# Half of the second FFN's input weights read while the last attention tile is computed

## The chip, the cores and the metric

The kernel runs on all 8 cores of one Trainium2 chip. Each core takes two of the 16 sequences (4096 tokens of 1024 channels) and runs the whole model on them in one launch; the cores exchange nothing. The metric is the device time of the slowest core in microseconds (us).

A core has five engines, each with its own queue of instructions, which it works through in order: PE (TensorE, matrix products), ACT (ScalarE), DVE (VectorE), POOL (GpSimd) and SP, which here does nothing but issue DMAs. POOL issues DMAs too. An engine waits for another, or for a DMA, on a semaphore, and everything behind the waiting instruction on its queue waits with it.

## The reference, cut to what matters

```python
h = h + gmlp_mixer(rmsnorm(h, a_norm_g[0]), ...)          # phase A
h = h + conv_ffn(rmsnorm(h, f_norm_g[0]), f_w_in[0], ...)   # phase F0
kv = rmsnorm(h, kv_norm_g) @ w_kv                           # phase B
h = h + chunk_attention(rmsnorm(h, b_norm_g[0]), k, v, b_w_q[0], b_rel_bias[0], b_w_o[0])
h = h + conv_ffn(rmsnorm(h, f_norm_g[1]), f_w_in[1], ...)   # phase F1
out = rmsnorm(h, final_norm_g)

def conv_ffn(h, w_in, conv_w, conv_b, w_down):
    a = causal_depthwise_conv(h @ w_in, conv_w) + conv_b    # w_in is (1024, 5632)
    up, gate = jnp.split(a, 2, axis=-1)
    return (jax.nn.silu(gate) * up) @ w_down                # w_down is (2816, 1024)
```

Weights arrive in float32. The gain of a norm is folded into the rows of the weight that follows it, and products are computed in bf16. `f_w_in[1]` holds 1024 x 5632 float32 numbers, 23.07 MB, and every core reads all of it.

## The kernel before, in words

There are four phases, A, F0, B and F1, and each keeps its weights in the core's SBUF as bf16. A phase starts with a barrier (`S.barrier()`), at which every engine waits for the work and the DMAs of all others. Memory is then given out anew from the same base address, so a phase overwrites the one before it.

**Loading a weight.** `load_weight` reads a float32 matrix by 128 rows (one of 8 row blocks `c`) and at most 2048 columns into a staging buffer, and an engine writes it to its bf16 place, scaled by the gain. For `f_w_in` each row block is three pieces, of 2048, 2048 and 1536 columns, so that there are 24. Pieces alternate between two paths: DMA from SP and conversion on ACT, or DMA from POOL and conversion on DVE. Phase F1 has six staging buffers, three for each path. A buffer's next DMA waits until its last piece is converted. Another barrier follows, then the tiles begin.

**Phase A does it otherwise for F0.** It reads `f_w_in0` while its own tiles run: 32 pieces of 128 x 1408, one for each tile, through two staging buffers (`pf_dma` from SP, `pf_cast` on ACT). F0 then finds its matrix in place.

**Phase B.** `phase_attn` loads Wk, Wv, Wq and Wo (16384 bytes a partition each, in this order from the base), and then goes over 32 tiles of 128 tokens. The attention of a tile (`attn`) goes over 16 heads. For head `hd` it issues `s_part(hd + 2)`, the scores of a later head (five 128x128 products on PE, then their exponentials on ACT in two instructions, 128x512 and 128x128), then `pv_part(hd)`, the product with V, then `m_part(hd + 2)`, a multiplication on DVE. After each head come background steps from a table `bg`: in the course of tile `gi` they load, normalize, transpose and project tile `gi + 1` (`u_load`, `u_norm0`, `u_norm1`, `u_T`, `u_K`, `u_Q`, `u_V`) and apply the output projection to tile `gi - 1` (`out_T`, `out_wo`). Tile 31 has no next tile, so its table holds only the output steps of tile 30. After it stand its own output steps: eight transposes, 16 products of 512 columns, two additions and a store of 512 KB. The order of all this is the order in which the Python code calls it.

**Phase F1.** After its barrier and the load of `f_w_in1` it goes over 16 tiles of 256 tokens. During the first of them it also reads `f_w_down1` in 22 pieces of 128 x 1024 through two buffers: the DMA from SP, the conversion on ACT, the next DMA of that buffer after it.

All helpers record their instructions in one place each, so a profile names the helper's line: L193 matrix products, L198 transposes, L190 ACT, L206 and L217 DVE, L109 every DMA. Nearly all SBUF tiles are parts of one buffer `big`, all PSUM tiles parts of `ps`.

Of the kernel before, what the change touches and what calls it, by code (L numbers as in the profile page):

```python
# [6 lines left out]
F32 = mybir.dt.float32  # L7
BF16 = mybir.dt.bfloat16
AF = mybir.ActivationFunctionType
# [4 lines left out]
NTOK = 4096  # L14
SEQ = 2048
DFF = 2816
# [125 lines left out]
class Builder:  # L142
# [76 lines left out]
    def MS(self, eng, ap, val, reads, writes):  # L219
        self.S.op(eng, lambda e: e.memset(ap, val), reads, writes)  # L220

    def load_weight(self, dst, src, C, N, scale, stage, Rstage, Rscale, ctr):
        PIECE = 2048
        for c in range(C):
            for n0 in range(0, N, PIECE):
                pn = min(PIECE, N - n0)
                s = ctr[0] % len(stage)
                ctr[0] += 1
                st = stage[s][:, 0:pn]
                self.S.dma("sp" if s % 2 == 0 else "pool", st, src[c * 128:(c + 1) * 128, n0:n0 + pn], Rstage[s],  # L230
                           writes=[Rstage[s]])
                o = dst[:, c, n0:n0 + pn]
                if s % 2 == 0:
                    if scale is None:
                        self.ACT(o, st, AF.Copy, [Rstage[s]], [])
                    else:
                        self.ACT(o, st, AF.Copy, [Rstage[s], Rscale], [], scale=scale[:, c:c + 1])
                else:
                    if scale is None:
                        self.CP("dve", o, st, [Rstage[s]], [])  # L240
                    else:
                        self.TS("dve", o, st, scale[:, c:c + 1], None, ALU.mult, None,
                                [Rstage[s], Rscale], [])
# [211 lines left out]
            if i + 1 < NT:  # L455
                stVN(i + 1)

    def phase_ffn(self, hin_d, hout_d, Rin, Rout, w, l, final, win_preloaded=False):
        S = self.S
        S.barrier()  # L460
        self.off = self.const_base
        Win = self.alloc([8, 2 * DFF], BF16)
        Wd = self.alloc([22, 1024], BF16)
        cw = self.alloc([44, 4], F32)
        gcol = self.alloc([8], F32)
        gfb = self.alloc([1024], F32) if final else None
        mark = self.off
        stage = [self.alloc([2048], F32) for _ in range(NSTAGE)]
        Rstage = [Res("stage%d" % i) for i in range(NSTAGE)]
        Rg = Res("gcol")  # L470
        ctr = [0]
# [4 lines left out]
            Rgf = Res("gfb")  # L476
            S.dma("sp", gfb, w["final_g"].partition_broadcast(128), Rgf, writes=[Rgf])
        if not win_preloaded:
            self.load_weight(Win, w["f_w_in%d" % l], 8, 2 * DFF, gcol, stage, Rstage, Rg, ctr)
        S.barrier()  # L480
        self.off = mark
        TT_ = 256
# [14 lines left out]
        RhnT = [Res() for _ in range(2)]  # L497
# [5 lines left out]
        Rmisc = [Res("m6"), Res("m7")]  # L503
# [122 lines left out]
                up_silu(tt, 21)  # L626
                up_prod(tt, 21)

    def phase_attn(self, hin_d, hout_d, Rin, Rout, w):
        S = self.S  # L630
        S.barrier()
        self.off = self.const_base
        Wk = self.alloc([8, 1024], BF16)
        Wv = self.alloc([8, 1024], BF16)
# [6 lines left out]
        ncb = self.alloc([16], F32)  # L641
        gkv = self.alloc([8], F32)
        gq = self.alloc([8], F32)
        Qz = [self.alloc([8, 2, 128], BF16) for _ in range(2)]
        mark = self.off
        stage = [self.alloc([2048], F32) for _ in range(4)]
        btile = self.alloc([16, 2, 128], F32)
        Rstage = [Res("stage%d" % i) for i in range(4)]
        Rg = Res("g")
        ctr = [0]  # L650
# [3 lines left out]
        for q in Qz:  # L654
            self.MS("pool", q.rearrange("p a b c -> p (a b c)"), 0.0, [], [Rz])
        S.dma("sp", gkv, w["kv_gcol"][:, :], Rg, writes=[Rg])
        Rg2 = Res("g2")
        S.dma("sp", gq, w["b_gcol"][:, :], Rg2, writes=[Rg2])
        Rbt = Res("bt")
# [23 lines left out]
        O_sb = [self.alloc([1024], BF16) for _ in range(2)]  # L683
        OT = [self.alloc([8, 128], BF16) for _ in range(2)]
        rc = [self.alloc([2], F32) for _ in range(2)]

        Rh = [Res() for _ in range(3)]
        Rxn = [Res() for _ in range(2)]
        Rst = [Res() for _ in range(2)]
        RhnT = [Res() for _ in range(2)]  # L690
# [11 lines left out]
        Rmisc = RpS  # L702
# [40 lines left out]
        def u_K(gi, hb):  # L743
            s = gi % 2
            i = gi % 16
            m = nextm()
            pm = self.bank(misc_bank[m])
            for prl in range(4):
                pr = hb * 4 + prl
                for k in range(8):  # L750
                    self.MM(pm[:, prl * 128:(prl + 1) * 128], Wk[:, k, pr * 128:(pr + 1) * 128], hnT[s][:, k, :],
                            k == 0, k == 7, [RhnT[s]], [Rmisc[m]], signal=(prl == 3 and k == 7))
            evac(KT[:, hb * 4:(hb + 1) * 4, i * 128:(i + 1) * 128], pm.rearrange("p (a b) -> p a b", a=4, b=128),
                 [Rmisc[m]], [RKT[i]])

        def u_V(gi, half):
            s = gi % 2
            i = gi % 16
            m = nextm()
            pm = self.bank(misc_bank[m])  # L760
            for k in range(8):
                self.MM(pm, hnT[s][:, k, :], Wv[:, k, half * 512:(half + 1) * 512], k == 0, k == 7,
                        [RhnT[s]], [Rmisc[m]], signal=(k == 7))
            evac(V[:, i, half * 8:(half + 1) * 8, 0:64], pm.rearrange("p (a b) -> p a b", a=8, b=64),
                 [Rmisc[m]], [RV[i]])

        def u_Q(gi, hb):
            s = gi % 2
            m = nextm()
            pm = self.bank(misc_bank[m])  # L770
            for prl in range(4):
                pr = hb * 4 + prl
                for k in range(8):
                    self.MM(pm[:, prl * 128:(prl + 1) * 128], Wq[:, k, pr * 128:(pr + 1) * 128], hnT[s][:, k, :],
                            k == 0, k == 7, [RhnT[s]], [Rmisc[m]], signal=(prl == 3 and k == 7))
            pv = pm.rearrange("p (a b) -> p a b", a=4, b=128)
            evac(Qz[s][0:64, hb * 4:(hb + 1) * 4, 0, :], pv[0:64], [Rmisc[m]], [RQz[s]])
            evac(Qz[s][64:128, hb * 4:(hb + 1) * 4, 1, :], pv[64:128], [Rmisc[m]], [RQz[s]], bump=False)
# [87 lines left out]
        def out_wo(gi, half):  # L866
            s = gi % 2
            m = nextm()
            pm = self.bank(misc_bank[m])
            for k in range(8):  # L870
                self.MM(pm, OT[s][:, k, :], Wo[:, k, half * 512:(half + 1) * 512], k == 0, k == 7,
                        [ROT[s]], [Rmisc[m]], signal=(k == 7))
            self.TT("dve", hin[gi % 3][:, half * 512:(half + 1) * 512], pm, hin[gi % 3][:, half * 512:(half + 1) * 512], ALU.add,
                    [Rmisc[m], Rh[gi % 3]], [Rh[gi % 3]])
            if half == 1:
                S.dma("pool", hout_d[gi * 128:(gi + 1) * 128, :], hin[gi % 3], Rsto[gi % 3], reads=[Rh[gi % 3]], writes=[Rout[gi]])
# [6 lines left out]
        for gi in range(NT):  # L883
            bg = bg_units(gi + 1) if gi + 1 < NT else {}
            if gi >= 1:
                bg.setdefault(0, []).insert(0, lambda g=gi - 1: out_T(g))
                bg.setdefault(1, []).append(lambda g=gi - 1: out_wo(g, 0))
                bg.setdefault(3, []).append(lambda g=gi - 1: out_wo(g, 1))
            attn(gi, bg)
        out_T(NT - 1)  # L890
        out_wo(NT - 1, 0)
# [14 lines left out]
def build_program(phases):  # L906
    nc = bass.Bass("TRN2", target_bir_lowering=False)
    es = ExitStack()
    with es:
        hin_d = nc.dram_tensor("hin", [NTOK, D], F32, kind="ExternalInput").ap()  # L910
        hout_d = nc.dram_tensor("hout", [NTOK, D], F32, kind="ExternalOutput").ap()
        B = Builder(nc, es)
        w = {}
        for ph in phases:
            for name, shape in PHASE_INPUTS[ph]:
                w[name] = B.din(name, shape)
        NT = NTOK // 128
        cur_d, cur_R = hin_d, [Res("in%d" % i) for i in range(NT)]
        for pi, ph in enumerate(phases):
            last = pi == len(phases) - 1  # L920
            if last:
                nxt_d = hout_d
            else:
                nxt_d = nc.dram_tensor("hmid%d" % pi, [NTOK, D], F32, kind="Internal").ap()
            nxt_R = [Res("h%d_%d" % (pi, i)) for i in range(NT)]
            pre = (pi + 1 < len(phases) and phases[pi + 1] == "F0")
            if ph == "A":
                B.phase_gmlp(cur_d, nxt_d, cur_R, nxt_R, w, prefetch_ffn=pre)
            elif ph == "F0":
                B.phase_ffn(cur_d, nxt_d, cur_R, nxt_R, w, 0, False, win_preloaded=(pi > 0 and phases[pi - 1] == "A"))  # L930
            elif ph == "B":
                B.phase_attn(cur_d, nxt_d, cur_R, nxt_R, w)
            elif ph == "F1":
                B.phase_ffn(cur_d, nxt_d, cur_R, nxt_R, w, 1, True)
            cur_d, cur_R = nxt_d, nxt_R
        B.S.barrier()
        with nc.Block() as block:
            B.S.replay(block)
    return nc
# [67 lines left out]
```

How the kernel before makes its waits and increments, by code:

```python
            def body(e, items=items):  # L131
                for it in items:
                    if it[0] == "wait":
                        e.wait_ge(sem[it[1]], it[2])
                    else:
                        ins = it[1](e)
                        if it[2] is not None:
                            ins.then_inc(sem[it[2]], it[3])
```

## Time and profile before

| | us |
|---|---|
| median of 2 runs | 3965.33 (3963.21 to 3967.45) |
| the profiled execution, its time | 3720.21 |
| its span, slowest core (core 0) | 3718.7 |
| spans of the eight cores | 3694.1 to 3718.7 |
| PE busy in the span | 3102.7 (83%) |
| ACT busy | 2007.0 (54%) |
| DVE busy | 2162.8 (58%) |
| bytes moved by DMA, core 0 | 242.20 MB, mean 65 GB/s |

Times inside the execution are counted from the span's start. Core 0 leaves the last attention tile and enters F1 at about 2530, and starts F1's first tile at about 2606. "Busy" is time in which an engine executes; the column in square brackets at the end of a timeline row is the idle time before it and what ended it.

### The profile page before, as it was taken

The page shows a single profiled execution, that of the slowest core. Times are in us where ns is not written, and L with a number is a line of the kernel's source. Part 1 is how long each engine was busy: PE and PEld are TensorE (multiplying, and loading weights), DVE is VectorE, ACT ScalarE, POOL GpSimd, SP SyncE. Part 2 cuts the span into 40 slices and gives each one's busy share as a digit, 9 for nine tenths or more (in the row PEclk, how much of TensorE's full clock was granted, in tenths as well). Part 3 has the DMA queues.
Part 4 walks back from the last instruction along what each step waited for, and adds up shares of the span by engine and source line. Part 5 has one row for each costly group of instructions (what it writes and reads, how often), then busy time and mean ns, then how long its engine had stood idle before and what let it go on. Part 6 is the DMA issues. An engine that isn't in the chain of part 4 may idle for free.

```text
span 3718.7 us, 85939 instructions; the slowest of 8 cores (3694.1 to 3718.7 us)
## 1 busy us (share of the span) xinstructions
PE 3102.7 (83%) x28552; PEld 2245.9 (60%) x28552; DVE 2162.8 (58%) x5049; ACT 2007.0 (54%) x3944; POOL 780.6 (21%) x1299
## 2 busy tenths in 40 slices
PE   0999969999999999358888788881699999999997
PEld 0666646767677776146666566660466666666665
DVE  1333346766767676335665565562566666666665
ACT  2555555555555554336666566662755555555553
POOL 1111112333233232300000000000233233323322
PEclk9999979999999999679999999995899999999999
DMA  6444341101010100421111111117401001110000
GB/s 180 142 150 147 133 151 45 44 27 42 29 41 30 37 34 18 153 97 36 39 44 36 38 45 36 36 36 260 159 35 36 24 35 35 35 35 24 35 24 24
DMA packets 62529, 242.20 MB, mean 65 GB/s; under 512 B 7698, under 2 KB 8978, under 8 KB 59924
## 3 DMA queue, kind: packets, MB, share of 16 engines
q1 hardware_dynamic: 37908, 143.37, 11.9%
q0 software_dynamic: 24192, 93.33, 6.8%
q8 instruction: 242, 3.96, 0.4%
q14 instruction: 187, 1.53, 0.1%
HBM read 169.57 MB, written 67.11 MB: 64 GB/s over the span
## 4 chain that ended last, share of the span: by engine, by line
PE 70%; DVE 9%; issue 7%; DMA 6%; ACT 6%; DVEq 0%; POOL 0%; SPq 0%; ACTq 0%; POOLq 0%
PE ps L193 69%; ACT big L190 6%; DVE big L213 5%; DVE big L217 3%; DMA big<-f_w_in 2%; PE ps L198 1%; DMA big<-a_w_in 1%; DVE big L202 1%; DMA big<-f_w_down 1%; DMA big<-w_kv 1%; DVE big L206 1%; DMA big<-hmid 0%; DVEq L134 0%; DMA big<-a_w_out 0%; DMA hmid<-big 0%
## 5 line engine op out<-in xcount | busy, mean ns | idle before, releaser
L193 PE MATMUL ps<-big 128*128 128x258 bf16 (+3 forms) x27264 | 3040.2, 271 | 297.7 <-DVE big L213 131.3
L193 PEld LDWEIGHTS ps<-big 128*128 128x128 bf16 x27264 | 2168.9, 99 | 1139.9 <-issue 406.7
L190 ACT ACTIVATE big<-ps,big 128x256 f32<-128x256 f32 (+3 forms) x2400 | 1176.8, 537 | 693.8 <-PE ps L193 649.3
L213 DVE SCALAR_TENSOR_TENSOR big<-ps,big 128x256 f32<-128x256 f32 x2816 | 1268.7, 480 | 369.1 <-ACT big L190 189.9
L190 ACT ACTIVATE big<-big 128x256 f32<-128x256 f32 (+4 forms) x1156 | 774.3, 685 | 614.7 <-DVE big L213 246.8
L202 POOL TENSOR_TENSOR big<-big 128x256 bf16<-128x256 f32 (+1 forms) x896 | 618.7, 691 | 1108.1 <-ACT big L190 634.6
L202 DVE TENSOR_TENSOR big<-ps,big 128x512 f32<-128x512 f32 (+1 forms) x288 | 215.9, 750 | 435.8 <-PE ps L193 435.8
L198 PE MATMUL ps<-big 128*128 128x128 bf16 x1288 | 102.4, 225 | 301.6 <-ACT big L190 233.3
L190 ACT ACTIVATE big<-ps 128x512 bf16<-128x512 f32 (+1 forms) x192 | 141.6, 737 | 341.5 <-PE ps L193 337.0
L217 DVE COPY big<-ps 128x130 f32<-128x130 f32 (+1 forms) x417 | 179.3, 442 | 206.9 <-PE ps L198 148.5
L198 PEld LDWEIGHTS ps<-big 128*128 128x128 bf16 x1288 | 84.1, 100 | 315.7 <-issue 306.5
L202 DVE TENSOR_TENSOR big<-big 128x384 bf16<-128x384 bf16 (+3 forms) x513 | 172.1, 338 | 175.1 <-ACT big L190 169.8
L209 POOL TENSOR_SCALAR big<-big 128x1 f32<-128x1 f32 x192 | 35.9, 187 | 1117.8 <-ACT big L190 1114.0
L206 DVE TENSOR_SCALAR big<-big 128x64 bf16<-128x64 f32 (+3 forms) x546 | 148.4, 320 | 170.1 <-DMA big<-f_w_in 61.3
L109 POOL DMA_DIRECT2D hmid<-big x96 | 58.0, 604 | 436.7 <-DVE big L202 428.5
L213 DVE SCALAR_TENSOR_TENSOR big<-big 128x1024 bf16<-128x1024 f32 (+1 forms) x64 | 82.0, 1281 | 91.8 <-ACT big L190 69.2
L217 DVE CAST big<-ps 128x512 bf16<-128x512 f32 (+1 forms) x128 | 88.1, 689 | 31.6 <-PE ps L193 30.1
L839 DVE RECIPROCAL big<-big 128x2 f32<-128x2 f32 x256 | 42.7, 167 | 27.1 <-DVE big L217 0.9
L190 ACT ACTIVATION_READ_ACCUMULATOR big<-big 128x1 f32 x192 | 37.5, 195 | 0.0
L109 POOL DMA_DIRECT2D hout<-big x32 | 20.1, 627 | 66.0 <-DVE big L213 66.0
L190 ACT ACT_TABLE_LOAD x4 | 5.1, 1283 | 47.1 <-DVE big L206 35.7
L220 POOL MEMSET big<- 128x16 bf16 (+3 forms) x8 | 19.1, 2405 | 12.6 <-DVE big L217 8.8
(18 smaller groups left out, 43.0 us busy)
## 6 DMA issues: line engine op xcount, KB each, us to landing
hmid<-big POOLq DMA_DIRECT2D x96, 512.0 KB, 3.8
big<-hmid SPq DMA_DIRECT2D x96, 512.0 KB, 3.4
big<-f_w_in SPq DMA_DIRECT2D x32, 704.0 KB, 4.3
big<-f_w_down SPq DMA_DIRECT2D x44, 512.0 KB, 4.2
big<-hin SPq DMA_DIRECT2D x32, 512.0 KB, 3.3
hout<-big POOLq DMA_DIRECT2D x32, 512.0 KB, 3.0
big<-f_w_in POOLq DMA_DIRECT2D x8, 1024.0 KB, 14.8
big<-f_w_in SPq DMA_DIRECT2D x8, 1024.0 KB, 14.8
```

Source lines behind the costliest of these rows:

```text
L109: fn = lambda e: e.dma_start(out=out, in_=in_)
L190: self.S.op("act", lambda e: e.activation(out=out, in_=in_, func=func, **kw), reads, writes)
L193: self.S.op("pe", lambda e: e.matmul(out, lhsT=lhsT, rhs=rhs, start=start, stop=stop), reads, writes, signal=signal)
L198: self.S.op("pe", lambda e: e.transpose(out=out, in_=in_, identity=ident), reads, writes, signal=signal)
L202: self.S.op(eng, lambda e: e.tensor_tensor(out=out, in0=in0, in1=in1, op=op), reads, writes)
L206: self.S.op(eng, lambda e: e.tensor_scalar(out=out, in0=in0, scalar1=s1, scalar2=None, op0=op0), reads, writes)
L209: self.S.op(eng, lambda e: e.tensor_scalar(out=out, in0=in0, scalar1=s1, scalar2=s2, op0=op0, op1=op1), reads, writes)
L213: self.S.op("dve", lambda e: e.scalar_tensor_tensor(out=out, in0=in0, scalar=scalar, in1=in1, op0=op0, op1=op1), reads, writes)
L217: self.S.op(eng, lambda e: e.tensor_copy(out=out, in_=in_), reads, writes)
L220: self.S.op(eng, lambda e: e.memset(ap, val), reads, writes)
L839: self.S.op("dve", lambda e_: e_.reciprocal(out=rc[ob], in_=o3[:, :, 64]), [Rosb[ob]], [Rrc[ob]])
```

## The change

Phase B gets a switch `prefetch_ffn`, set when F1 follows. With it:

- The bf16 place of F1's matrix (`Winp`) is laid over phase B's memory from the same base address. Row blocks 0 to 3 take 4 x 11264 = 45056 bytes a partition, which falls on Wk, Wv and most of Wq; Wo and all behind it stay untouched.
- In the last tile (31), whose background table is nearly empty, 16 pieces of 128 x 1408 of `f_w_in1` (row blocks 0 to 3, four each, 704 KB a piece, 11.53 MB) are read through two new staging buffers. Pieces 0 and 1 are issued ahead of the tile; after head `n` come the conversion of piece `n` on ACT and then the DMA of piece `n + 2` on SP.
- The products that read Wk, Wv and Wq name a common resource `RWdead`, and the conversions write it, so that none begins before the last product with these weights is done.
- F1's gain column is loaded at the start of phase B too.
- F1's own load starts at row block 4: 12 pieces in place of 24. It is the same two paths and six buffers.

```diff
@@ load_weight
-        for c in range(C):
+        for c in range(c0, C):
@@ phase_ffn
-            self.load_weight(Win, w["f_w_in%d" % l], 8, 2 * DFF, gcol, stage, Rstage, Rg, ctr)
+            self.load_weight(Win, w["f_w_in%d" % l], 8, 2 * DFF, gcol, stage, Rstage, Rg, ctr, c0=win_c0)
@@ phase_attn
+        self.off = self.const_base
+        Winp = self.alloc([8, 2 * DFF], BF16)
         self.off = self.const_base
         Wk = self.alloc([8, 1024], BF16)
...
+        if prefetch_ffn:
+            RgF = Res("gcolF")
+            S.dma("sp", gcolF, w["f_gcol1"][:, :], RgF, writes=[RgF])
...
+        pstage = [self.alloc([1408], F32) for _ in range(2)]
+        Rps = [Res("ps0"), Res("ps1")]
+        RWdead = Res("wkvq")
+        pieces = [(c, n0) for c in range(4) for n0 in range(0, 2 * DFF, 1408)]
+
+        def pf_dma(n):
+            c, n0 = pieces[n]
+            S.dma("sp", pstage[n % 2], w["f_w_in1"][c * 128:(c + 1) * 128, n0:n0 + 1408], Rps[n % 2],
+                  writes=[Rps[n % 2]])
+
+        def pf_cast(n):
+            c, n0 = pieces[n]
+            self.ACT(Winp[:, c, n0:n0 + 1408], pstage[n % 2], AF.Copy, [Rps[n % 2]], [RWdead], scale=gcolF[:, c:c + 1])
...
-                            k == 0, k == 7, [RhnT[s]], [Rmisc[m]], signal=(prl == 3 and k == 7))
+                            k == 0, k == 7, [RhnT[s], RWdead], [Rmisc[m]], signal=(prl == 3 and k == 7))
...
+            if prefetch_ffn and gi == NT - 1 and NT == NTOK // 128:
+                bg.setdefault(-1, []).extend([lambda: pf_dma(0), lambda: pf_dma(1)])
+                for hd_ in range(16):
+                    bg.setdefault(hd_, []).append(lambda n=hd_: pf_cast(n))
+                    if hd_ + 2 < 16:
+                        bg.setdefault(hd_, []).append(lambda n=hd_ + 2: pf_dma(n))
             attn(gi, bg)
```

The order of ACT's instructions, at the end of phase B and the start of F1 (128x512 and 128x128 from `ps` are a head's two exponentials, 128x1408 a new conversion, 128x2048 and 128x1536 those of F1's load):

```order
+L190 ACTIVATE big<-ps,big 128x512
+L190 ACTIVATE big<-ps,big 128x128
+L190 ACTIVATE big<-big 128x1408
+L190 ACTIVATE big<-ps,big 128x512
+L190 ACTIVATE big<-ps,big 128x128
+L190 ACTIVATE big<-big 128x1408 x3
 L190 ACTIVATE big<-big 128x2048
-L190 ACTIVATE big<-big 128x1536
-L190 ACTIVATE big<-big 128x2048 x2
-L190 ACTIVATE big<-big 128x1536
-L190 ACTIVATE big<-big 128x2048 x2
 L190 ACTIVATE big<-big 128x1536
```

Between the exponentials of two heads there now stands a conversion, thirteen of them ahead of the last head's exponentials and three behind; six of the twelve conversions of F1's load are gone.

The order of SP's DMAs around the end of phase B (32 loads of `hmid`, one for each attention tile, end phase B's part):

```order
 L109 DMA big<-hmid 128x1024 x32
+L109 DMA big<-f_w_in 128x1408 x16
 L109 DMA big<-f_gcol 128x8
 L109 DMA big<-f_cw 128x176
 L109 DMA big<-final_g 128x1024
 L109 DMA big<-f_w_in 128x2048
-L109 DMA big<-f_w_in 128x1536
-L109 DMA big<-f_w_in 128x2048 x2
-L109 DMA big<-f_w_in 128x1536
-L109 DMA big<-f_w_in 128x2048 x2
 L109 DMA big<-f_w_in 128x1536
```

The 16 new DMAs stand between the load of tile 31's input and F1's first DMA; no other DMA is queued between them.

## Rows read from the trace of the kernel before

**Rows 1.** The page, 40 slices of the span: PE busy, granted clock, bytes moved.
```profile
PE   0999969999999999358888788881699999999997
PEclk9999979999999999679999999995899999999999
GB/s 180 142 150 147 133 151 45 44 27 42 29 41 30 37 34 18 153 97 36 39 44 36 38 45 36 36 36 260 159 35 36 24 35 35 35 35 24 35 24 24
```

**Rows 2.** Timeline of PE: start, duration, work [idle before <-what ended it].
```profile
2495.97 0.44 PE L193 MATMUL ps<-big 128*128 128x128 bf16 x5 [0.18 <-ACT big L190]
...
2515.35 0.43 PE L193 MATMUL ps<-big 128*128 128x65 bf16 x5 [1.23 <-DVE big L202]
2517.22 1.01 PE L198 MATMUL ps<-big 128*128 128x128 bf16 x8 [1.44 <-DVE big L206]
2519.28 6.30 PE L193 MATMUL ps<-big 128*128 128x512 bf16 x16 [1.05 <-DVE big L217]
2617.69 1.01 PE L198 MATMUL ps<-big 128*128 128x128 bf16 x8 [92.10 <-ACT big L190]
```

**Rows 3.** Timeline of ACT, tile 31 and F1's load.
```profile
2495.73 2.61 ACT L190 ACTIVATE big<-ps,big 128x512 bf16<-128x512 f32 x6
2498.55 0.94 ACT L190 ACTIVATE big<-ps,big 128x512 bf16<-128x512 f32 x2 [0.21 <-PE ps L193]
2502.24 1.78 ACT L190 ACTIVATE big<-ps,big 128x512 bf16<-128x512 f32 x4 [2.75 <-PE ps L193]
2504.87 9.17 ACT L190 ACTIVATE big<-ps,big 128x512 bf16<-128x512 f32 x20 [0.84 <-PE ps L193]
2547.20 2.00 ACT L190 ACTIVATE big<-big 128x2048 bf16<-128x2048 f32 x1 [33.16 <-DMA big<-f_w_in]
...
2575.76 2.00 ACT L190 ACTIVATE big<-big 128x2048 bf16<-128x2048 f32 x1 [4.49 <-DMA big<-f_w_in]
...
2604.02 2.00 ACT L190 ACTIVATE big<-big 128x2048 bf16<-128x2048 f32 x1 [1.22 <-DMA big<-f_w_in]
```

**Rows 4.** Timeline of SP's DMA queue, 2430 to 2690.
```profile
2451.98 0.32 SPq L109 DMA_DIRECT2D big<-hmid  x1
2530.20 0.33 SPq L109 DMA_DIRECT2D big<-f_gcol  x1
...
2606.61 0.81 SPq L109 DMA_DIRECT2D big<-f_w_down  x2
...
2629.19 52.14 SPq L109 DMA_DIRECT2D big<-f_w_down  x20
```

**Rows 5.** Chain that ended last, 2499 to 2618: start, duration, what.
```profile
2526.99 3.08 DMA hmid<-big
...
2604.02 2.01 ACT big L190
```

**Rows 6.** Stretches: busy of PE, PEld, DVE, ACT, POOL, granted clock, DMA share, GB/s.
```profile
2540.00:2550.00 10.00, 0.00 (x0) 0.00 (x0) 2.57 (x2) 2.00 (x1) 1.06 (x2) 0.50 0.98 308
2560.00:2570.00 10.00, 0.00 (x0) 0.00 (x0) 1.74 (x2) 2.88 (x3) 1.05 (x2) 0.50 1.01 330
2590.00:2600.00 10.00, 0.00 (x0) 0.00 (x0) 2.57 (x2) 4.00 (x2) 0.00 (x0) 0.50 1.02 414
```

**Rows 7.** SP's queue of core 3, the same step.
```profile
2508.85 0.33 SPq L109 DMA_DIRECT2D big<-f_gcol  x1
```

**Rows 8.** DMAs of f_w_down, F1's first tile: issue to landing.
```profile
DMA to landing us min/median/max: 3.2/3.9/4.9
```

**Rows 9.** DMAs of f_w_in in phase A, pieces of 128x1408.
```profile
L109 SPq DMA_DIRECT2D big<-f_w_in x32: 327/328/1368, 75.2 to 440.5; - x32
DMA to landing us min/median/max: 4.0/4.3/9.4
```

**Rows 10.** ACT by form, phase A: count, busy, mean ns, idle before.
```profile
L190 ACT ACTIVATE big<-big 128x1408 bf16<-128x1408 f32 x31 | 45.0, 1452 | 0.0
```

More of the change, by code:

```diff
@@ L220, in MS, with load_weight @@
         self.S.op(eng, lambda e: e.memset(ap, val), reads, writes)
-    def load_weight(self, dst, src, C, N, scale, stage, Rstage, Rscale, ctr):
+    def load_weight(self, dst, src, C, N, scale, stage, Rstage, Rscale, ctr, c0=0):
         PIECE = 2048
-        for c in range(C):
+        for c in range(c0, C):
             for n0 in range(0, N, PIECE):
@@ L456, in phase_gmlp, with phase_ffn @@
                 stVN(i + 1)
-    def phase_ffn(self, hin_d, hout_d, Rin, Rout, w, l, final, win_preloaded=False):
+    def phase_ffn(self, hin_d, hout_d, Rin, Rout, w, l, final, win_preloaded=False, win_c0=0):
         S = self.S
@@ L627, in phase_ffn, with phase_attn @@
                 up_prod(tt, 21)
-    def phase_attn(self, hin_d, hout_d, Rin, Rout, w):
+    def phase_attn(self, hin_d, hout_d, Rin, Rout, w, prefetch_ffn=False):
         S = self.S
         S.barrier()
+        self.off = self.const_base
+        Winp = self.alloc([8, 2 * DFF], BF16)
         self.off = self.const_base
@@ L643, in phase_attn @@
         gq = self.alloc([8], F32)
+        gcolF = self.alloc([8], F32)
         Qz = [self.alloc([8, 2, 128], BF16) for _ in range(2)]
@@ L762, in u_V @@
                 self.MM(pm, hnT[s][:, k, :], Wv[:, k, half * 512:(half + 1) * 512], k == 0, k == 7,
-                        [RhnT[s]], [Rmisc[m]], signal=(k == 7))
+                        [RhnT[s], RWdead], [Rmisc[m]], signal=(k == 7))
             evac(V[:, i, half * 8:(half + 1) * 8, 0:64], pm.rearrange("p (a b) -> p a b", a=8, b=64),
@@ L774, in u_Q @@
                     self.MM(pm[:, prl * 128:(prl + 1) * 128], Wq[:, k, pr * 128:(pr + 1) * 128], hnT[s][:, k, :],
-                            k == 0, k == 7, [RhnT[s]], [Rmisc[m]], signal=(prl == 3 and k == 7))
+                            k == 0, k == 7, [RhnT[s], RWdead], [Rmisc[m]], signal=(prl == 3 and k == 7))
             pv = pm.rearrange("p (a b) -> p a b", a=4, b=128)
@@ L931, in build_program @@
             elif ph == "B":
-                B.phase_attn(cur_d, nxt_d, cur_R, nxt_R, w)
+                B.phase_attn(cur_d, nxt_d, cur_R, nxt_R, w,
+                             prefetch_ffn=(pi + 1 < len(phases) and phases[pi + 1] == "F1"))
             elif ph == "F1":
-                B.phase_ffn(cur_d, nxt_d, cur_R, nxt_R, w, 1, True)
+                B.phase_ffn(cur_d, nxt_d, cur_R, nxt_R, w, 1, True,
+                            win_c0=(4 if (pi > 0 and phases[pi - 1] == "B") else 0))
             cur_d, cur_R = nxt_d, nxt_R
```

## The prediction

> **What bounds the kernel now.** I read first the page's 40 slices [rows 1]. PE is busy nine tenths or more in most of them, and three places fall out: slice 0, slices 16 and 17, and slice 27, which has 2 tenths of PE, the highest transfer rate after the start (260 GB/s) and a granted clock of 5 tenths. Slice 27 is the passage from phase B to F1, the only place that the change touches. A piece of it is worth its full time there, because nothing else runs. The timeline of PE gives its size [rows 2]: between the last product of phase B and the first transpose of F1, PE idles for 92.1 us, at the end of which it waits for ACT. The timeline of ACT shows what stands in the gap [rows 3]: conversions of `f_w_in`, each after a wait for its DMA. The chain of waits says the same [rows 5]: the store of the last tile (3.08 us), the barrier, DMA and ACT by turns, up to the last conversion. So F1's load is bound by transfers: 308 to 330 GB/s at a DMA share of 0.98 to 1.01 while the cores load together, and 414 GB/s near its end [rows 6], when core 3, which entered the phase 21.3 us before core 0 [rows 4, 7], and others are through. No arithmetic bounds it.
>
> The other half of the reading is what the last tile looks like, since the work is moved there. Tile 31 begins at 2495.97 [rows 2]. The exponentials of heads 0 to 2 end at 2498.34, those of head 15 at 2514.04 [rows 3]. From there to F1's first DMA at 2530.20 [rows 4] it is 16.2 us: the last head's product, transposes, 16 products in 6.30 us, and the store [rows 2, 5].
>
> **The change, part by part.**
>
> *Saved: half of F1's load.* Before, it lasts from 2530.2 to 2606.0 [rows 3, 4], 75.8 us for 24 pieces. Bounds for 12 pieces: the sixth conversion of ACT (the twelfth piece or so) ended at 2577.8, which is 47.6 us, so at least 28.2 us are saved. At the late rate of 414 GB/s, 12.05 MB (with the final gain) take 29.1 us, with some 3 us ahead and 2 us of conversion 34 us, so at most 42 us are saved. Between these I go by ACT's own pace: first conversion 17.0 us after the barrier, then eleven intervals in 56.8 us, 5.17 each; six conversions are 17.0 + 5 x 5.17 + 2.0 = 44.8 us. **Saved: 31 us.** I stay near the lower bound because all cores still load together at first.
>
> *Added: 16 pieces in tile 31.* Sixteen DMAs on SP and sixteen conversions on ACT. A conversion of this form takes 1.45 us [rows 10]. Alone that would be 23.2 us on an engine that works in order, and it stands between the exponentials. But a conversion also waits for its DMA, and only two buffers exist: the next DMA of a buffer goes out when its conversion is done. What counts is the cycle C of one buffer, landing + conversion + handover, in which two pieces are done. The trace has this pattern once: F1's `f_w_down`, two buffers, SP and ACT, 512 KB a piece. Twenty issues in 52.14 us [rows 4] are 19 intervals of 2.73 us, so its C is 5.45 us, with a median landing of 3.9 us [rows 8]. The new pieces are 192 KB larger, which at 308 to 330 GB/s is 0.6 us more of landing, and their conversion is about 0.4 us longer (1.45 us for 1408 columns, so by the columns 1.06 for 1024). **C = 6.5 us.** Bounds: phase A's same pieces landed in 4.0 us at best and 9.4 at worst [rows 9], which gives C = 5.9 (little growth over the 5.45) and 11.3 (9.4 + 1.45 + 0.5).
>
> A page of the Trainium skill speaks against pieces of this size: "DMA: Bandwidth & Descriptors", section "Bandwidth", wants 1 MiB or more a transfer, and the fit in its section "Anatomy of one DMA", a fixed 2.0 us plus the bytes at 436 GB/s, would give 3.65 us for one. The trace's smallest, 4.0 us, is over that. By the page's figure C would be about 5.2 us and the whole result some 8 us better than mine.
>
> *When the last exponentials come.* Pieces 0 and 1 land early: the SP instruction before them went out at 2451.98 [rows 4] and nothing holds them. Conversion 0 follows the exponentials of head 2, ending at 2498.34 + 1.45 = 2499.8. Thirteen conversions (0 to 12) stand ahead of head 15's exponentials. Conversion 12 uses the buffer of conversion 0, six cycles later: 2499.8 + 6 x 6.5 = 2538.8. With 0.9 us for the two exponentials and the 16.2 us from there, F1's first DMA goes out at 2555.9, **25.7 us later** than before. In terms of C the delay is 6C - 13.3: 22 us at 5.9, 55 us at 11.3. Conversions 13 to 15 end 1.5 C = 9.8 us behind conversion 12, inside the 17.1 us of the output steps, and cost nothing; were the cycle longer than 11.4 us, they would set the barrier themselves.
>
> *Edits with no cost of their own.* The wait on `RWdead` is for products of tile 30's background, done before head 0 of tile 31. PE's ten small products a head (five take 0.44 us, five 0.43 [rows 2]) fit into some 3.2 us a head even at half that speed. The two buffers' waits at the barrier are for DMAs long landed. Two matters at the setup of phase B: one more issue on SP of 0.33 to 0.43 us, ahead of the bias table's load; I count **0.4 us**. F1's first tile is bound by `f_w_down` as before.
>
> *Sum:* -31 + 25.7 + 0.4 = -4.9 us. Most of what leaves the barrier comes back in the tile ahead of it, since two buffers move data slower than six. The durations are of an execution of 3720.21 us (span 3718.7), 6.2% under the median of 3965.33. The parts touched wait for DMAs and not for PE, so I carry the difference over unscaled: **3960 us**.
>
> **The rivals.**
>
> *Faster: the pieces land in time.* If a landing took under 3.3 us, ACT alone would set the pace, 1.45 + 0.92 = 2.37 us a head. Then conversion 12 ends at 2499.8 + 12 x 2.37 = 2528.2, the delay is 15 us, the sum -16 us: 3949. With a full 42 us of saving it would be 3939. For it: ACT idles for part of tile 31 and SP's queue is empty. Against it: the least of 32 landings is 4.0 us [rows 9], and `f_w_down` waits at 3.9 [rows 8].
>
> *Slower: transfers of eight cores meet.* All cores run this prefetch at nearly the same time, and core 0, the last by 21 us [rows 4, 7], has its second half while others already load with six buffers. If its landings rise towards 9.4 us [rows 9], C is 11.3, the delay 55 us, and the sum +24 us: 3989. It decides from C = 7.4 us on, where delay and saving are equal. For it: 308 GB/s under load against 414 [rows 6]. Against it: the 9.4 us was measured behind three other loads at the start of phase A, and `f_w_down` is read by all cores at once too, at most 4.9 us [rows 8].
>
> *It costs nothing in tile 31* (the exponentials run ahead of the conversions): -31 us, 3934. ACT's order forbids it.
>
> *It doesn't do what it says*: the 12 pieces are not left out, or come twice. The order of instructions shows them gone; 3965 or a little more.
>
> **How the numbers follow.** The forecast with C from 5.9 to 8 us and a saving of 28 to 42 us spans 3946 to 3973 and has a chance of 0.64. Landings on time: 0.10. Costs nothing: 0.03. Meeting transfers, 3973 to 3990: 0.20. No effect: 0.03. Between the forecast and the rivals on both sides I take the range 3942 to 3984, which leaves out the upper end of the slower rival and the lowest one. About 2%, 79 us here, is what a measurement can tell from no change; no case comes near it on either side, the largest being -31 and +24 us. I leave 0.03 for over 2% faster and 0.04 for over 2% slower, for what the sum has missed, and 0.93 for within.
>
> **What would show it.** In the changed kernel's trace: PE's idle time before F1's first transpose falls to about 60 us, in which ACT does six conversions; tile 31 grows from 20 us to some 45, with ACT waiting for `f_w_in` between exponentials; SP issues the pieces 2 to 15 about 3.2 us apart. Issues at 2.4 us would speak for the faster rival, above 3.7 us for the slower one. The prediction is wrong if F1's load falls by less than 28 us or if the conversions don't hold the exponentials up.

## The result, and the profile after

The changed kernel takes 0.9972 of the time of before (95% interval 0.996 to 0.9984), some 10 us of 3720 (6 to 15 us). The direction is as forecast and the gain is twice as large. The forecast of 3960 us, with its range of 3942 to 3984, is wrong: of the change's 20 compared executions 19 are at 3704 to 3714 us and one is at 3735 us (median of all 3708.5), and the 13 of before are at 3716 to 3728 us (median 3720.3). In part of the executions of either kernel the cores of a die are granted a lower clock and the time is up to 4134 us; both runs of before that were shown ahead of the prediction (3963 and 3967 us) lie in that region, and the comparisons here leave such runs out.

The profiled execution took 3707.82 us, its span was 3706.2 us, and its slowest core is core 4. Below is the timeline of SP's DMA queue of that core (start, duration, what is issued); it answers to [rows 4].

```profile
2494.76 40.03 SPq L109 DMA_DIRECT2D big<-f_w_in  x14
2546.79 0.33 SPq L109 DMA_DIRECT2D big<-f_gcol  x1
...
2548.11 29.62 SPq L109 DMA_DIRECT2D big<-f_w_in  x6
2589.58 0.80 SPq L109 DMA_DIRECT2D big<-f_w_down  x2
```

F1's load lasts from 2546.79 to 2589.58, 42.8 us, where 76.4 us stood before. The fourteen DMAs that wait for a conversion go out in 40.03 us, 13 intervals of 3.05 us: the cycle of a buffer is 6.1 us. The timeline of ACT, answering to [rows 3], shows what they wait on, and in its last two lines the first and the last of the six conversions of F1's load:

```profile
2490.72 2.61 ACT L190 ACTIVATE big<-ps,big 128x512 bf16<-128x512 f32 x6
2493.18 1.51 ACT L190 ACTIVATE big<-big 128x1408 bf16<-128x1408 f32 x1
...
2521.43 1.47 ACT L190 ACTIVATE big<-big 128x1408 bf16<-128x1408 f32 x1 [0.32 <-DMA big<-f_w_in]
2522.80 0.93 ACT L190 ACTIVATE big<-ps,big 128x512 bf16<-128x512 f32 x2
2524.47 1.47 ACT L190 ACTIVATE big<-big 128x1408 bf16<-128x1408 f32 x1 [0.74 <-DMA big<-f_w_in]
...
2530.34 1.47 ACT L190 ACTIVATE big<-big 128x1408 bf16<-128x1408 f32 x1 [0.75 <-DMA big<-f_w_in]
2531.71 0.93 ACT L190 ACTIVATE big<-ps,big 128x512 bf16<-128x512 f32 x2
2532.92 1.47 ACT L190 ACTIVATE big<-big 128x1408 bf16<-128x1408 f32 x1 [0.28 <-DMA big<-f_w_in]
...
2564.25 2.00 ACT L190 ACTIVATE big<-big 128x2048 bf16<-128x2048 f32 x1 [24.21 <-DMA big<-f_w_in]
...
2586.99 2.00 ACT L190 ACTIVATE big<-big 128x2048 bf16<-128x2048 f32 x1 [0.70 <-DMA big<-f_w_in]
```

A conversion, the exponentials of a head, a wait for a DMA, and the same again. The last exponentials end at 2532.64, where the conversion ahead of them ended at 2531.81. PE, answering to [rows 2], waits less ahead of F1 (57.8 us against 92.1) and more inside tile 31:

```profile
2490.97 0.44 PE L193 MATMUL ps<-big 128*128 128x128 bf16 x5 [0.18 <-ACT big L190]
...
2524.34 0.97 PE L193 MATMUL ps<-big 128*128 128x65 bf16 x10 [1.65 <-DVE big L202]
...
2537.57 4.61 PE L193 MATMUL ps<-big 128*128 128x512 bf16 x15 [1.43 <-ACT big L190]
2599.95 1.01 PE L198 MATMUL ps<-big 128*128 128x128 bf16 x8 [57.77 <-ACT big L190]
```

From the tile's first product to F1's first DMA it is 55.8 us (2490.97 to 2546.79), against 34.2 before [rows 2, 4].

One core and one execution say little about 10 us. So here are the means of all eight cores, for every kernel that was run, from two marks on SP's queue: *tail* is from the load of tile 31's input to F1's first DMA, *load* from there to the first `f_w_down` DMA.

| kernel | tail us | load us | sum us | ratio to before (95% interval) |
|---|---|---|---|---|
| before, two executions | 77.2, 77.7 | 75.3, 75.8 | 152.5, 153.4 | |
| the change, two executions | 101.3, 100.1 | 41.6, 41.3 | 142.9, 141.4 | 0.9972 (0.996 to 0.9984) |
| e1: half load, no prefetch | 77.8 | 43.1 | 120.9 | 0.990 (0.9883 to 0.9917) |
| e2: conversions without DMAs (cores 4 to 7) | 89.2 | 43.5 | 132.7 | none |
| e3: DMAs without conversions | 78.4 | 41.6 | 120.0 | 0.9897 (0.9879 to 0.9914) |
| e4: four buffers | 91.8 | 41.8 | 133.6 | 0.994 (two runs) |
| e5: eight on DVE, eight at the end | 84.3 | 42.9 | 127.1 | 0.9914 (0.9896 to 0.9931) |
| e6: eight on POOL, eight at the end | 95.6 | 42.1 | 137.7 | 0.9956 (0.9934 to 0.9978) |
| e7: all sixteen at the end | 95.1 | 41.4 | 136.5 | 0.9946 (0.993 to 0.9962) |
| e8: full load, old data in half | 77.4 | 75.7 | 153.1 | 0.999 (0.997 to 1.0011) |

Between the means of two executions each, the change adds 23.3 us to the tail and takes 34.1 us off the load: -10.8 us, and the times say 10 us.

### The profile page after: what moved, and what is told of

The parts are those of the page before. It is cut to its first block, busy times and chain, and to the rows that moved or that the text cites. A ratio compares the mean times of both kernels' runs of the same rounds, so it can differ in the third digit from the quotient of the medians.

```text
span 3706.2 us, 85750 instructions; the slowest of 8 cores (3686.7 to 3706.2 us)
## 1 busy us (share of the span) xinstructions
PE 3084.8 (83%) x28331; PEld 2249.6 (61%) x28552; DVE 2155.8 (58%) x5043; ACT 2019.9 (55%) x3954; POOL 777.8 (21%) x1293
## 4 chain that ended last, share of the span: by engine, by line
PE 70%; DVE 9%; issue 7%; ACT 6%; DMA 6%; DVEq 0%; POOL 0%; SPq 0%; ACTq 0%; POOLq 0%
PE ps L193 69%; ACT big L190 6%; DVE big L213 5%; DVE big L217 3%; DMA big<-f_w_in 2%; PE ps L198 1%; DMA big<-f_w_down 1%; DMA big<-a_w_in 1%; DVE big L202 1%; DMA big<-w_kv 1%; DVE big L206 0%; DVEq L134 0%; DMA big<-hmid 0%; DMA big<-b_w_o 0%; DMA hmid<-big 0%
## 5 line engine op out<-in xcount | busy, mean ns | idle before, releaser
L193 PE MATMUL ps<-big 128*128 128x128 bf16 (+3 forms) x27043 | 3022.7, 271 | 343.4 <-DVE big L213 134.9
L190 ACT ACTIVATE big<-big 128x256 f32<-128x256 f32 (+3 forms) x1166 | 787.3, 690 | 592.8 <-DVE big L213 246.6
L206 DVE TENSOR_SCALAR big<-big 128x64 bf16<-128x64 f32 (+2 forms) x540 | 140.4, 307 | 138.7 <-DMA big<-a_w_in 37.9
```

The lines of the kernel that those rows point to most:

```text
L190: self.S.op("act", lambda e: e.activation(out=out, in_=in_, func=func, **kw), reads, writes)
L193: self.S.op("pe", lambda e: e.matmul(out, lhsT=lhsT, rhs=rhs, start=start, stop=stop), reads, writes, signal=signal)
L206: self.S.op(eng, lambda e: e.tensor_scalar(out=out, in0=in0, scalar1=s1, scalar2=None, op0=op0), reads, writes)
```

## The experiments

Theory: the load is worth the time of its transfers, and the tail pays for two things, the waits for two buffers and the conversions that stand ahead of exponentials on ACT. Rivals: the conversions are the whole cost; or the transfers of eight cores meet, wherever they are put.

**e1: the saved term alone.** In phase B the five lines that schedule the prefetch are replaced by `pass`; F1 still starts at row block 4.

```diff
-                bg.setdefault(-1, []).extend([lambda: pf_dma(0), lambda: pf_dma(1)])
-                for hd_ in range(16):
...
+                pass
```

> F1 loads only its last 12 pieces and nothing is read or converted in tile 31: row blocks 0 to 3 of the weight are left out, so the output is not the reference's. It measures the saved term alone. My account (saved time is that of half the transfers, the rest is paid in tile 31): tile 31 as before, 34 us from its first product to F1's first DMA; F1's load 43 us against 76; total 33 us below before, ratio 0.991. If the whole passage is instead set by something other than transfers (conversions, the queue), the load falls by less than 28 us and the ratio is above 0.9925.

Measured: tail 77.8 us, load 43.1 us, ratio 0.990, some 37 us (31 to 44) off. This is SP's queue of its slowest core:

```profile
2444.56 0.32 SPq L109 DMA_DIRECT2D big<-hmid  x1
2523.06 0.33 SPq L109 DMA_DIRECT2D big<-f_gcol  x1
...
2566.99 0.80 SPq L109 DMA_DIRECT2D big<-f_w_down  x2
```

The load falls by 32 us with nothing read ahead, and by 34 us in the change. The saving is that of twelve pieces fewer, and the rest of the change can only cost.

**e2: the conversions alone.**

```diff
                 for hd_ in range(16):
                     bg.setdefault(hd_, []).append(lambda n=hd_: pf_cast(n))
-                    if hd_ + 2 < 16:
-                        bg.setdefault(hd_, []).append(lambda n=hd_ + 2: pf_dma(n))
```

> As the change, but only the first two DMAs of the prefetch are made; all sixteen conversions stand where they stood and convert the two buffers again and again (the weight's blocks 0 to 3 get wrong numbers). Takes the waits for DMAs out and leaves ACT's work in. My account (two buffers' cycle of 6.1 us sets the pace): a head falls from 3.05 to 2.4 us (1.45 conversion + 0.93 exponentials), from tile 31's first product to F1's first DMA it is 47 us against 56 in the change and 34 before; total 20 us below before, ratio 0.9945. Rival 'the conversions are the whole cost': stays at 56 us, ratio 0.9970.

There is no ratio for this kernel, and its profile is read on cores 4 to 7 alone, whose spans (3689 to 3702 us) and clocks (0.946 to 0.950) are as usual. The timeline of ACT, core 4:

```profile
2499.61 1.48 ACT L190 ACTIVATE big<-big 128x1408 bf16<-128x1408 f32 x1
2500.97 0.96 ACT L190 ACTIVATE big<-ps,big 128x512 bf16<-128x512 f32 x2
2501.78 1.50 ACT L190 ACTIVATE big<-big 128x1408 bf16<-128x1408 f32 x1
```

ACT has no gap, and a head takes 2.17 us. Expected were 2.4 us (1.45 + 0.93), but neighbouring instructions overlap by some 0.1 us each. The tail is 89.2 us, 12 us above before, against 23 in the change. So ACT's work is about half of the cost, and what goes with the DMAs, which this kernel lacks, is the other half. "The conversions are the whole cost" falls.

**e3: the transfers alone.**

```diff
-                bg.setdefault(-1, []).extend([lambda: pf_dma(0), lambda: pf_dma(1)])
-                for hd_ in range(16):
...
+                bg.setdefault(-1, []).extend([lambda n=n: pf_dma(n) for n in range(16)])
```

> The sixteen DMAs of the prefetch go out one behind the other from SP into the two buffers, with no conversion at all (blocks 0 to 3 are left out of the result). Takes ACT's part out and leaves the transfers in. My account: nothing in the last tiles waits for these transfers, so tile 31 is as before (34 us), F1's load 43 us, total 33 us below before, ratio 0.991, the same as with no prefetch at all. Rival 'the transfers of eight cores meet and cost time themselves': tile 31 or F1's load longer than without them by 5 us or more, ratio 0.9925 or above.

Measured: tail 78.4, load 41.6 us, ratio 0.9897, the same as e1. SP's queue, slowest core:

```profile
2442.77 0.32 SPq L109 DMA_DIRECT2D big<-hmid  x1
2443.13 43.58 SPq L109 DMA_DIRECT2D big<-f_w_in  x16
2520.52 0.33 SPq L109 DMA_DIRECT2D big<-f_gcol  x1
```

With nothing to wait for but their own buffers' last transfers, the sixteen go out in 43.58 us, from the middle of tile 29 to the end of tile 30 (tile 31's first product is at 2486.48 on this core), and cost nothing that these means show. In the change DMAs 2 to 15 come later, in tile 31, because the conversions that free their buffers stand there. "Transfers meet and cost time themselves" falls by the bounds set ahead. What e3 does not show is that a whole prefetch could run a tile earlier: it has no conversions, and its pieces overwrite one another in two buffers.

It shows one thing more. With no conversion in the cycle, two buffers still need 2.88 us a piece (15 intervals in 43.25 us), beside 3.05 us in the change, and the median landing is 5.5 us on this core, beside 4.3 us. The likely reading is that a landing is not a fixed time to which the conversion adds, and that each takes longer when two are in flight all the time; but e3's transfers also stand beside other tiles than the change's, and no run separates the two.

**e4: four buffers.** `pstage` and `Rps` have four members, `n % 2` becomes `n % 4`, four DMAs stand ahead of the tile, and piece `n + 4` follows conversion `n`.

> The change with four staging buffers in place of two, four DMAs ahead of the tile; the result is complete. My account: the cycle of one buffer no longer decides, ACT's own work does, at 2.4 us a head (or the transfers at 704 KB in 2.2 us): tile 31 to F1's first DMA 47 us against 56, total 20 us below before, ratio 0.9945. Rival 'transfers meet' (the pace is that of the memory, not of two buffers): stays at 3.0 us a head and a ratio of 0.9970. Rival 'conversions are the whole cost': the same 0.9970.

Measured: tail 91.8 us, load 41.8 us; its two compared runs took 3698 and 3699 us, beside four of before at 3718 to 3722 us. The timeline of ACT:

```profile
2505.74 1.52 ACT L190 ACTIVATE big<-big 128x1408 bf16<-128x1408 f32 x1
2507.10 1.00 ACT L190 ACTIVATE big<-ps,big 128x512 bf16<-128x512 f32 x2
2508.56 1.47 ACT L190 ACTIVATE big<-big 128x1408 bf16<-128x1408 f32 x1 [0.45 <-DMA big<-f_w_in]
```

Most waits are gone, and the tail is within 3 us of e2, where no DMA is waited for at all. Two buffers' waits cost the change about 9 us.

**e7: conversions behind the last exponentials.** Four buffers; the conversions leave `bg` and stand between `attn(31)` and `out_T(31)`.

```diff
             attn(gi, bg)
+        if prefetch_ffn:
+            for n_ in range(16):
+                pf_cast(n_)
+                if n_ + 4 < 16:
+                    pf_dma(n_ + 4)
         out_T(NT - 1)
```

> Four buffers, all sixteen conversions on ACT behind the last exponentials. The result is complete. My account: exponentials as before; four pieces are there, twelve come at 2.2 us or at ACT's 1.45, so the conversions last about 29 us from the last exponentials, where the output steps need 14 to 16; F1's barrier 13 us later than before, 91 us from the load of tile 31's input; total 20 us below before, ratio 0.9945. Rival 'conversions hold up nothing, transfers do' gives the same here, and differs in e5.

Measured: tail 95.1 us, ratio 0.9946. The exponentials run as before, and then the conversions outlast the output steps:

```profile
2513.06 5.55 ACT L190 ACTIVATE big<-big 128x1408 bf16<-128x1408 f32 x4
...
2543.97 1.47 ACT L190 ACTIVATE big<-big 128x1408 bf16<-128x1408 f32 x1 [0.25 <-DMA big<-f_w_in]
```

They last 32.4 us where I expected 29: the twelve late pieces come at 2.24 us each, with waits for DMAs between them. The tail was expected at 91 us. With all conversions behind the exponentials, the cost moves to the barrier.

**e5: both places, each as far as it is free.** Four buffers. Pieces 0 to 7 are converted on DVE, one after every second head; pieces 8 to 15 on ACT behind the last exponentials.

```diff
+                for n_ in range(8):
+                    bg.setdefault(2 * n_, []).append(lambda n=n_: pf_cast(n, "dve"))
+                    bg.setdefault(2 * n_, []).append(lambda n=n_ + 4: pf_dma(n))
             attn(gi, bg)
+        if prefetch_ffn:
+            for n_ in range(8, 16):
+                pf_cast(n_)
+                if n_ + 4 < 16:
+                    pf_dma(n_ + 4)
```

> Four buffers; pieces 0 to 7 are converted on DVE after every second head of tile 31, pieces 8 to 15 on ACT behind the last exponentials, where ACT has nothing else for 14 us. The result is complete. My account (only what stands ahead of exponentials costs, and only at its own length): DVE loses some 0.5 us a piece, so tile 31 grows by about 4 us instead of 22; from the load of tile 31's input to F1's barrier 82 us against 101 in the change and 92 with four buffers on ACT; F1's load 42; total 29 us below before, ratio 0.992. Rival 'transfers meet': twelve pieces behind the first four still come at 3 us each, ratio 0.996 or above.

Measured: tail 84.3 us, load 42.9 us, ratio 0.9914 (0.9896 to 0.9931), some 32 us off. It computes the whole result and beats both kernels. The timelines of DVE, of ACT and of SP's queue, core 0:

```profile
2502.52 0.95 DVE L206 TENSOR_SCALAR big<-big 128x1408 bf16<-128x1408 f32 x1
2503.38 0.28 DVE L217 COPY big<-ps 128x130 f32<-128x130 f32 x1
```

```profile
2501.20 1.78 ACT L190 ACTIVATE big<-ps,big 128x512 bf16<-128x512 f32 x4 [0.63 <-DVE big L206]
2506.76 1.47 ACT L190 ACTIVATE big<-big 128x1408 bf16<-128x1408 f32 x1 [3.79 <-DMA big<-f_w_in]
...
2523.25 1.47 ACT L190 ACTIVATE big<-big 128x1408 bf16<-128x1408 f32 x1 [1.57 <-DMA big<-f_w_in]
```

```profile
2439.18 0.32 SPq L109 DMA_DIRECT2D big<-hmid  x1
...
2525.40 0.33 SPq L109 DMA_DIRECT2D big<-f_gcol  x1
```

Expected were a tail of 82 us and a ratio of 0.992. The exponentials end at 2502.98 and the last conversion at 2524.72, 0.7 us ahead of F1's first DMA at 2525.40. So the barrier now waits for it. The last eight pieces come every 2.36 us, where "transfers meet" asked for 3 us. From the load of tile 31's input (2439.18) to the end of the exponentials it is 63.8 us, against 62.1 in before [rows 3, 4]: DVE's conversions cost some 1.7 us there, on this one core, and most of the 7 us by which the mean tail is above before are the last conversions, each after a wait for its DMA.

**e6: POOL in place of DVE.** The same with `"pool"`.

> The same with POOL in place of DVE. POOL is idle in tile 31 and nothing queues behind it but the last store. My account: if a piece takes POOL 2.4 us or less, tile 31 is as before and the total 31 us below before, ratio 0.9915. POOL's additions cost 0.7 us for 256 columns, by which a piece could take up to 3.8 us; then eight take 30 us, ACT's eight stand behind them, F1's barrier is 10 us later than in tile 31 of before, ratio 0.994.

Measured: tail 95.6 us, ratio 0.9956. The timeline of POOL, core 0:

```profile
2491.29 7.91 POOL L206 TENSOR_SCALAR big<-big 128x1408 bf16<-128x1408 f32 x2 [16.16 <-PE ps L193]
2504.70 0.60 POOL L109 DMA_DIRECT2D hmid<-big  x1 [5.50 <-DVE big L202]
2505.34 22.97 POOL L206 TENSOR_SCALAR big<-big 128x1408 bf16<-128x1408 f32 x6
```

A piece takes POOL 3.8 to 4.0 us. That is the slower case of the expectation, but the barrier came 18 us later than in before and not 10. The expectation had tile 31 itself as before. It is not: on this core the exponentials of the tile last from 2491.75 to 2523.81, 32.1 us, against 18.3 us in before [rows 3]. The timeline of DVE shows where the 14 us come from. Here are the two multiplications of 64 columns that it does for each pair of heads, in e6 while POOL converts, and in before:

```profile
2505.50 3.78 DVE L206 TENSOR_SCALAR big<-big 128x64 bf16<-128x64 f32 x2
...
2513.15 3.77 DVE L206 TENSOR_SCALAR big<-big 128x64 bf16<-128x64 f32 x2
```

```profile
2506.86 0.42 DVE L206 TENSOR_SCALAR big<-big 128x64 bf16<-128x64 f32 x2
```

The same two instructions take 3.78 us in place of 0.42, and the first pair ends at 2509.28, about where POOL's first piece of that row does (2505.34 + 22.97 / 6 = 2509.17). So DVE was held up for the length of a piece, and PE and the exponentials behind it waited. A second thing that the expectation had left out: POOL's store of tile 30 stands between its conversions and waits 5.5 us for DVE.

**e8: do the numbers matter?** F1's load runs in full, but the first twelve pieces are written to the places of the last twelve.

```diff
-                o = dst[:, c, n0:n0 + pn]
+                o = dst[:, c + shift if c < shift else c, n0:n0 + pn]
```

> The kernel before with all its 24 pieces loaded and converted, but the first twelve are written to the places of the last twelve and overwritten there, so that row blocks 0 to 3 of F1's weight hold what phase B left: the output is not the reference's, the work and its order are those of before. It tells whether the runs that leave half of the weight out are faster by more than their passage to F1 (37 and 38 us against 32) because of the numbers multiplied. If so: 5 us below before and a granted clock of 0.95 or above in F1, ratio 0.9985. If the numbers do not matter: ratio 1.000.

Measured: 0.999, interval 0.997 to 1.0011, which doesn't separate the two answers. The rest of F1 does: from its first `f_w_down` DMA to the end it is 1114 us here, the mean of the cores, 1113 and 1114 in before, 1113 in both executions of the change, and 1111 in e1 and e3. Old numbers in half of the weight don't shorten it. The 3 us in e1 and e3 stay unexplained; e4 and e7, which compute the whole result, have 1112 and 1111 us, so at least part of the difference is within the scatter.

**e9 and e10: before and the change once more**, for second profiles.

> The kernel before once more, for a second execution with a profile. The first gave 77.2 us from the load of tile 31's input to F1's barrier and 75.3 us for F1's load (means of the cores). Expected within 1 us of each, 152.5 us in sum; a sum of 157 us would explain why most runs gain some 5 us more than their passage shows against that one execution.

> The change once more, for a second execution with a profile. Expected as in the first: 101 us to F1's barrier, 42 us for F1's load, 143 us in sum, within 1.5 us.

They are the second values in the table. The sum for before is 153.4 us, so the first execution was no exception. That several kernels gain 3 to 6 us more by their times than by their sums is within the intervals of the ratios, but stands on one side; it is open.

## Why the prediction was right or wrong, point by point

**The failed step is the base:** "The parts touched wait for DMAs and not for PE, so I carry the difference over unscaled: **3960 us**." The difference was put on a median of two runs at 3965, while the profiled execution, on whose durations the whole sum was built, had taken 3720.21 us. The 28 runs of before, those two included, go from 3716 to 4095 us, and the 13 of them that are compared, 3716 to 3728 us, are at the profile's level. -4.9 us on 3720 would have been 3715 us, 7 us above the measured median of 3708.5. A gap of 6.2% between two times of one kernel was noted and not used to widen the range. The mechanism, a saving by fewer transfers and a cost by two buffers' cycle, held; its sum came out at half of what was measured, as the terms below show.

**What bounds: right.** The passage is bound by transfers, and only this passage changed: phases A and F0 together last 1513 to 1516 us (means of the cores; 1519 on the four cores of e2), phase B's load 80 to 82 us, and F1 behind its load 1110 to 1114 us.

**Saved, 31 us: too small, 34.1 us measured**, inside its bounds of 28 and 42. The mis-sized part is ACT's mean pace. On core 4 the first conversion comes 17.5 us behind the barrier (17.0 taken), but the five intervals after it last 22.7 us, 4.55 each, in place of 5.17: three of 5.0 to 6.1 us, then 3.8 and 2.3 us. The load is 42.8 us on that core against 44.8 computed.

**Added, 25.7 us: 23.3 us measured.** C was put at 6.5 us and came out as 6.1 us, which by 6C - 13.3 is 23.3 us. That the mean of the cores is the same to the tenth is luck: core 4, where C was read, comes 21.6 us later by its own marks (55.8 against 34.2 us), since its output steps were 2 us shorter. The landings on core 4 had a median of 4.3 us, with 0.6 us of growth over `f_w_down`'s 3.9 [rows 8] expected; with no conversion between them it was 5.5 us (e3). The smallest landing there is 3.9 us. The fit of the Trainium skill, "DMA: Bandwidth & Descriptors", section "Anatomy of one DMA — SWDGE (gpsimd) path", gave 3.65 us as an estimate. The section gives it for DMAs that GpSimd issues, and these are SP's; the trace is above it by 0.25 us at the smallest and by 0.65 us at the median. The prediction's 5.2 us for C by that figure left out most of its own handover of 0.5 us; with it the estimate is 5.6 us, and the result some 5 us better in place of 8. By e2 and e4 the 23 us are two halves, 12 us of ACT's own work and 9 to 11 us of waits for two buffers.

**The setup of phase B, 0.4 us: not to be seen.** Its load lasts 79.9 and 80.4 us in the two executions of the change, with the extra DMA, and 81.8 and 81.7 us in before.

**The output steps: 16.2 us taken, 14.15 us on core 4** (2532.64 to 2546.79), since the 16 products (15 of them recorded) ran in 4.61 us and not 6.30. The granted clock there rose from 0.50 to 1.00 at about 2540, in their middle; in before it stayed at 0.50 up to about 2524, near their end. In the second execution of the change they took 5.72 us. The mean over the cores has this in it.

**Conversions 13 to 15 are free: right** in the change (the last ended at 2540.0, barrier at 2546.8), and e5 and e7 show where it ends.

**The rivals.** *The pieces land in time*: e4 and e2 make it so, and gain 9 to 12 us more, about the 11 us that the prediction computed. *Transfers of eight cores meet*: it needed a C above 7.4 us, and C was 6.1 us; the landing of 9.4 us in phase A [rows 9] did not come back on core 4, where the longest was 7.4 us, nor on another core (8.9 us at most); and e3's transfers cost nothing by themselves. Its premise, that core 0 is the last by 21 us, was read from two cores alone, and each core's times count from the start of its own span. *Costs nothing in tile 31*: excluded by ACT's order, seen in the timeline.

**The signs named ahead** came: PE's idle time of 57.8 us (about 60 expected), tile 31's heads in 42.7 us (2490.97 to the end of the last head's product at 2533.67; some 45 expected), DMAs of SP 3.05 us apart (3.2 expected).

**The sum of it:** -4.9 against -10.8 us by the profiles. The two large terms erred by 2.4 and 3.1 us to the same side, and in their difference that doubles the result.

## What to carry to other kernels

A prefetch costs what its conversions hold up, and what they wait for when too few buffers feed them. Put the conversions where an engine has slack behind its last urgent work, give the stream more buffers than two, and use a second engine where one has room (here 10 us became 32 us from the same bytes). Four buffers alone gave some 22 us (e4), and with all conversions behind the exponentials 20 us (e7); how much of e5's further gain is DVE's and how much the even split, no run separates. A second engine must be one whose work holds up no other: POOL's did (e6). Take the saving and the cost as two terms, each with its own run: half the load with no prefetch, and conversions with no DMAs. And compare the time given with that of the profiled execution before any sum is put on it; if they differ by more than the sum, the range must hold both.

## What the runs showed of the hardware that was not expected

- The same conversion (1408 columns, float32 to bf16 with a scale for each partition) takes 0.95 us on DVE, 1.47 us on ACT and 3.8 to 4.0 us on POOL.
- While POOL converts, two small multiplications on DVE that take 0.42 us in before take 3.78 us (e6, core 0).
- With more in flight each piece lands later, but pieces come more often: 704 KB land in a median of 4.3 us with two buffers (core 4 of the change) and 7.7 us with four (core 3 of e4), and a piece comes every 3.05 us with two (the change) and every 2.24 us with four (e7).
- Sixteen DMAs of 704 KB in 43.6 us beside tiles 29 and 30 (e3) left tile 30 at 29.4 us from first product to first product, against 29.6 us in before.
- PE's clock falls earlier in tile 31 in the changed kernel, with the waits between heads. Before keeps 1.00 up to the last head and has 0.50 only in the output steps. The first row is before, core 0, from 4 us into the tile to the last head; the second is the change, core 4, from 29 to 39 us into it, in the columns of [rows 6]; 0.50 is the 1.2 GHz level.

```profile
2500.00:2514.00 14.00, 9.80 (x141) 7.00 (x138) 9.79 (x37) 10.54 (x24) 0.53 (x1) 1.00 0.10 40
2520.00:2530.00 10.00, 2.37 (x25) 1.76 (x25) 2.17 (x9) 8.02 (x12) 0.00 (x0) 0.50 0.76 250
```
